# A decoder layer with expert retrieval on one core: long VectorE steps split in parts, late dots and sums placed first in the static plan

**Profiler page.** The page is one execution under the profiler, slowest core; times in us unless marked ns, Lnnn a source line. Parts: engine busy times, 40 slices in busy tenths (PEclk is TensorE's granted clock), DMA queues, the critical chain, the costliest instruction groups (busy, mean ns, idle before and its releaser), DMA issues.

```text
span 3521.9 us, 36322 instructions
## 1 busy us (share of the span) xinstructions
PE 2567.4 (73%) x11039; PEld 1250.4 (36%) x11039; DVE 2286.3 (65%) x6398; ACT 1451.4 (41%) x4069; POOL 1213.9 (34%) x1084
## 2 busy tenths in 40 slices
PE   8994766675787865885799965785786765665757
PEld 7872322231344521341355621441432312222312
DVE  4337788668755588578856687568964468443655
ACT  2222445343622245645622346646622583332222
POOL 0002344344433334233423334334433433343443
PEclk9997878987899977898899997898987877788879
DMA  5644999999999999989999999889899887998998
GB/s 186 229 142 203 394 408 420 412 403 410 415 421 410 405 376 422 379 351 421 356 382 405 395 374 420 320 331 421 349 409 373 335 327 287 367 385 366 362 421 334
DMA packets 207347, 1279.13 MB, mean 363 GB/s; under 512 B 26417, under 2 KB 42449, under 8 KB 65425
## 3 DMA queue, kind: packets, MB, share of 16 engines
q0 software_dynamic: 155520, 1128.34, 78.8%
q1 hardware_dynamic: 51632, 148.47, 11.3%
HBM read 1251.14 MB, written 20.72 MB: 361 GB/s over the span
## 4 chain that ended last, share of the span: by engine, by line
DMA 32%; PE 31%; DVE 19%; ACT 8%; issue 5%; POOL 4%; SPq 0%; DVEq 0%; ACTq 0%; POOLq 0%
DMA weights<-in_uv,eid 28%; PE yacc L1216 11%; PE bank L1015 9%; DVE weights L1746 8%; POOL weights L2107 3%; PE bank L1176 3%; PE bank L1134 2%; ACT diag L2018 2%; ACT spare L2033 1%; ACT coef L2012 1%; PE bank L1071 1%; DVE weights L1679 1%; DVE weights L1402 1%; DVE weights L1675 1%; DMA out_ik_s<-spare 1%
## 5 line engine op out<-in xcount | busy, mean ns | idle before, releaser
L2107 POOL DMA_INDIRECT weights<-in_uv,eid x1056 | 1183.5, 1121 | 2129.7 <-PE yacc L1216 1632.8
L1746 DVE CUSTOM_DVE_ANT_0 weights<-weights,xp 128x1024 f32<-128x1024 f32 x1056 | 1272.6, 1223 | 791.2 <-DMA weights<-in_uv,eid 784.0
L1216 PE MATMUL yacc<-weights,diag 128*64 128x512 f32 (+1 forms) x4224 | 1270.6, 722 | 638.9 <-ACT diag L2018 638.6
L1216 PEld LDWEIGHTS yacc<-weights,diag 128*64 128x64 f32 (+1 forms) x4224 | 303.0, 155 | 1434.0 <-ACT diag L2018 928.2
L2008 ACT ACTIVATE gl<-hv 128x2 f32<-128x2 f32 x528 | 106.9, 202 | 1319.4 <-DVE hv L1746 1318.3
L2018 ACT ACTIVATE diag<-main,coef 128x64 f32<-128x64 f32 x1024 | 300.4, 340 | 31.9 <-PE yacc L1216 15.8
L2033 ACT ACTIVATE spare<-kv,cut 128x384 bf16<-128x384 f32 (+6 forms) x224 | 252.8, 1129 | 61.8 <-DVE cut L1573 44.3
L2012 ACT ACTIVATE coef<-gl,gate 128x1 f32<-128x1 f32 x1056 | 253.4, 287 | 17.3
L1015 PE MATMUL bank<-weights 128*128 128x256 f32 (+1 forms) x896 | 195.1, 377 | 1.1 <-DVE xp L1661 1.0
L1015 PEld LDWEIGHTS bank<-weights 128*128 128x128 f32 x896 | 166.9, 194 | 23.6 <-issue 1.7
L1134 PE MATMUL bank<-weights 128*128 128x512 f32 (+1 forms) x288 | 141.7, 627 | 9.9 <-DMA weights<-in_w_out 9.9
(11 more groups left out here) (292 smaller groups left out, 2654.2 us busy)
## 6 DMA issues: line engine op xcount, KB each, us to landing
weights<-in_w_out SPq DMA_DIRECT2D x72, 512.0 KB, 11.1
weights<-in_w_in SPq DMA_DIRECT2D x26, 1024.0 KB, 5.0
weights<-in_uv,eid POOLq DMA_INDIRECT x1056, 12.1
Hb<-h_scratch SPq DMA_DIRECT2D x7, 1700.0 KB, 11.1
Hb<-in_w_in SPq DMA_DIRECT2D x22, 512.0 KB, 15.1
ahead<-in_w_in SPq DMA_DIRECT2D x20, 512.0 KB, 13.1
h_scratch<-spare SPq DMA_DIRECT2D x52, 128.0 KB, 11.1
mid<-in_w_in SPq DMA_DIRECT2D x10, 512.0 KB, 10.5
```

The lines of the kernel that those rows point to most:

```text
L1216: mm = nc.tensor.matmul(yacc[p0:p0 + W, 512 * j:512 * (j + 1)], diag[:, n % 4, 0:W], ring[:, n % RING, D + 512 * j:D + 512 * (j + 1)], sta ...
L1746: ins = V.tensor_tensor_reduce(u, u, xp[:, t % 2, s % 2 if t < TILES else 0, :], 1.0, 0.0, ALU.mult, ALU.add, hv[:, n % RING:n % RING + 1])
L2107: pool.indirect_dma_start(dst, None, table, bass.IndirectOffsetOnAxis(ap=ids, axis=0)).then_inc(s, 16)
```

**Starting point.**

| | us |
|---|---|
| median of three runs | 3518.82 |
| lowest and highest | 3516.37, 3525.71 |
| profiled execution, own time | 3523.75 |
| span of its trace | 3521.9 |
| TensorE busy | 2567.4 (73%) |
| VectorE busy | 2286.3 (65%) |
| ScalarE busy | 1451.4 (41%) |
| GpSimd (POOL) busy | 1213.9 (34%) |

**Computes.**

```python
# attention: each query keeps the 256 keys with the highest index scores
_, sel = lax.top_k(sc, topk)
return sparse_attend(q_b, ka[bidx, sel], va[bidx, sel], valid)
...
# expert retrieval: 8 heads x 16 experts for each token
eid = jnp.take_along_axis(cid, si, axis=-1)
gate = jax.nn.softmax(sv, axis=-1)
hval = jnp.einsum('thkd,td->thk', u_emb[eid], xb).astype(F32)
coef = (gate * jax.nn.gelu(hval, approximate=False)).astype(xb.dtype)
return jnp.einsum('thk,thkd->td', coef, v_emb[eid])
...
y_prompt = rms_norm(hp, final_norm_w)
```

**Modification.**

`mask` becomes four steps for prompt tiles (two counts, scan, write) and six for the decode tile, `norm` three, `finish` two; each part is a step of its own in the list, with its own planned cost. In the planner, units and sums that have been ready for 5 us or more on its clock come before every other candidate near in time. A finish can be placed before the next tile's sums have begun if that tile's experts are not chosen yet, `nT` is held back while a finish is open, and the last sums of a tile are held back while an `nT` stands in the list whose query products do not. The search of the limit keeps its 32 counts.

```diff
-        steps += [Step("mask", t, 0, "D", 1.8 + 6.6 * w if t >= 2 else 0.6, 0, 0.3)]
+            steps += [Step("mask", t, k, "D", (1.5, 0.3, 0.1, 0.1)[k] + (1.1, 1.1, 1.7, 3.0)[k] * w, 0, 0.3) for k in range(4)]
+        else:
+            steps += [Step("mask", t, 0, "D", 0.6, 0, 0.3)]
...
-        steps += [Step("mask", t, 0, "D", 18.0, 0, 0.3)]
+        steps += [Step("mask", t, k, "D", 3.5 if k != 1 else 2.6, 0, 0.3) for k in range(6)]
...
-    steps += [Step("norm", t, 0, "D", 7.0, 0, 0.3), Step("pack", t, 0, "", 0, 1, 0.0), Step("nT", t, 0, "P", 3.0, 1, 1.8)]
+    steps += [Step("norm", t, k, "D", (4.4, 1.6, 1.6)[k], 0, 0.3) for k in range(3)]
+    steps += [Step("pack", t, 0, "", 0, 1, 0.0), Step("nT", t, 0, "P", 3.0, 1, 1.8)]
...
-PERIOD, ROW, LATENCY, NEAR = 400.0, 2.62, 3.4, 0.4
+PERIOD, ROW, LATENCY, NEAR, OVERDUE = 400.0, 2.62, 3.4, 0.4, 5.0
...
+            if what == "nT" and len(kept) > len(finished):
+                continue
...
-        if t in seeded and (t, k) in weighed:
+        if t in seeded and (t, k) in weighed and (k + 1 < units(t) or turned[0] == turned[1]):
             yield "P", weighed[t, k] + 1.0, t * PERIOD + PERIOD * k / units(0), "sums"
         t = len(finished)
-        if t in kept and (t + 1 in seeded or t == TILES):
+        if t in kept and (t + 1 in seeded or t + 1 not in chosen):
             if t in rowed:
                 yield "D", rowed[t], -1e8, "finish"
+            elif t not in scaled:
+                yield "D", kept[t], (t + 1.15) * PERIOD, "finish"
             elif not blocked(("frow", t, 0)):
-                yield "P", kept[t] - 2.0, -1e8, "frow"
+                yield "P", scaled[t] - 2.0, -1e8, "frow"
...
-            _, start, _, kind = min(near, key=lambda c: c[2])
+            late = [c for c in near if c[3] in ("unit", "sums") and clock[on] - c[1] >= OVERDUE]
+            _, start, _, kind = min(late or near, key=lambda c: c[2])
```

More of the change, by code:

```diff
@@ L202, in freed_later @@
     if kind == "wffn":
-        return ("norm", name[1], 0)
+        return ("norm", name[1], 2)
     if kind == "wfin":
-        return ("finish", name[1], 0)
+        return ("finish", name[1], 1)
     return None
@@ L418, in make_schedule @@
     chosen, keyed, mixed, seeded, finished, kept = {}, {}, {}, {}, {}, {}
-    rowed = {}
+    rowed, scaled, turned = {}, {}, [0, 0]
     weighed, summed = {}, {}
@@ L506, in make_schedule @@
                 keyed[t] = end
+            turned[0] += what == "nT"
+            turned[1] += (what, part) == ("peerq", 3)
             if what == "mixT":
@@ L544, in make_schedule @@
             t = len(finished)
-            s.append(("finish", t, 0))
+            s.append(("finish", t, int(t in scaled)))
             listed.add(s[-1])
-            clock["D"] = finished[t] = start + 5.0
+            if t in scaled:
+                clock["D"] = finished[t] = start + 1.6
+            else:
+                clock["D"] = scaled[t] = start + 4.4
     return s
@@ L567, in build @@
     rope_by = [16 * (1 + max(tiles[-1] + 1 - len(EARLY_TILES), 0)) for tiles in PASSES]
+    copied_out = {e[1]: sum(o[0] == "ycopy" for o in schedule[:k]) for k, e in enumerate(schedule) if e[0] == "nT"}
     score_no = {n[1:]: k for k, n in enumerate(n for n in short if n[0] == "score")}
@@ L975, in _ @@
                             sp.dma_start(xp[NS * q:NS * (q + 1), t % 2, 0, :], xp[0:NS, t % 2, 0, :]).then_inc(packed, 16)
-                elif what == "finish":
+                elif what == "finish" and part:
                     copied(sp, ("wfin", t, 1))
@@ L1589, in mask @@
                     limit, count, step = cut[0:R, 6:7], cut[0:R, 7:8], cut[0:R, 8:9]
[L1590 to L1599, removed]
                     N = (t + 1) * P if t < TILES else SL
@@ L1602, in mask @@
                     tied, ties = (S[:, 0:N], S[:, 1024:1024 + N]) if t < TILES else (spare[0:NS, 768:768 + w], spare[0:NS, 1288:1288 + w])
-                    for c in range(0, N, w):
-                        x = a[:, c:c + w]
+                    if part == 0:
+                        link(V.scalar_tensor_tensor(limit, low, -TINIEST, low, ALU.is_le, ALU.mult))
+                        link(V.tensor_scalar(limit, limit, sign, -1.0, ALU.mult, ALU.mult))
+                        link(V.scalar_tensor_tensor(step, limit, ULP, limit, ALU.mult, ALU.add))
+                        link(V.tensor_tensor(low, limit, step, ALU.min))
+                        link(V.tensor_tensor(limit, limit, step, ALU.max))
+                        link(V.tensor_scalar(compared(t), a, limit, 0.0, ALU.is_ge, ALU.add, accum_out=count))
+                        link(V.tensor_scalar(step, count, float(TOPK), CHOSEN, ALU.is_lt, ALU.mult))
+                        link(V.scalar_tensor_tensor(limit, limit, step, low, ALU.add, ALU.max))
+                        return
+                    if part == 1:
+                        link(V.tensor_scalar(compared(t), a, limit, 0.0, ALU.is_gt, ALU.add, accum_out=count))
+                        link(V.tensor_scalar(count, count, -1.0, float(TOPK), ALU.mult, ALU.add))
+                        return
+                    c = w * (part - 2) if t == SAMPLE else 0
+                    x = a[:, c:c + w]
+                    if t == SAMPLE or part == 2:
                         link(V.tensor_scalar(tied, x, limit, None, ALU.is_equal))
@@ L1608, in mask @@
                         link(V.tensor_tensor_scan(ties, tied, tied, step if c else 0.0, ALU.add, ALU.max))
+                    if t == SAMPLE or part == 3:
                         link(V.scalar_tensor_tensor(tied, ties, count, tied, ALU.is_gt, ALU.mult))
@@ L1611, in mask @@
                         ins = V.tensor_scalar(x, tied, -BIG, None, ALU.mult)
-                        if c + w < N:
+                    if part < (5 if t == SAMPLE else 3):
+                        if t == SAMPLE:
                             link(ins)
+                        return
                     ins.then_inc(mask_ready, 1)
@@ L1653, in norm @@
                 R = rows(t)
[L1654 to L1663, removed]
+                if part == 0:
+                    inverse_rms(tiny[0:R, 2:3], h1, R).then_inc(h1_ready, 1)
+                    dve.wait_ge(h1_ready, t + 1)
+                    return
+                j = part - 1
+                b = filled(dve, ("wffn", t, j))
+                c = slice(512 * j, 512 * (j + 1))
+                for g in range(2 if t < TILES else 1):
+                    p = slice(HALF * g, HALF * (g + 1)) if t < TILES else slice(0, NS)
+                    ins = V.scalar_tensor_tensor(xp[p, t % 2, g, c], h1[p, c], tiny[p, 2:3], b[p, :], ALU.mult, ALU.mult)
+                release(ins, ("wffn", t, j))
+                if j:
+                    released(dve, ("wffn", t, 1))
             def top16(groups):
@@ L1750, in finish @@
                 R = rows(t)
-                dve.wait_ge(y_kept, t + 1)
-                link(inverse_rms(tiny[0:R, 3:4], ykeep, R))
+                if part == 0:
+                    dve.wait_ge(y_kept, t + 1)
+                    link(inverse_rms(tiny[0:R, 3:4], ykeep, R))
+                    return
                 for j in range(2):
@@ L1977, in turn_norm @@
             def turn_norm(t, part):
-                if t >= 2:
-                    act.wait_ge(y_out, 16 * (t - 1))
+                if copied_out[t]:
+                    act.wait_ge(y_out, 16 * copied_out[t])
                 n = min(rows(t), HALF)
```

**Predicted.** The prediction took the gather of expert rows as the bound, with POOL waiting on sums; 62 us from splitting plus about 8 us from the overdue rule made 70 us less: 3450 us, 8 times in 10 between 3390 and 3525.

**After the run.** The kernel now needs 1.4% more time.

| | before | after |
|---|---|---|
| median of four runs, us | 3521.09 | 3570.85 |
| lowest and highest, us | 3516.37, 3525.71 | 3564.08, 3574.50 |
| ratio, 95% interval | | 1.0139, 1.0117 to 1.0161 |
| profiled execution, own time and span, us | 3523.75, 3521.9 | 3564.08, 3562.2 |
| POOL's waits for the sums (TensorE), us | 1632.8 | 1472.5 |

The kernel became 50 us slower. The bytes moved (1279.13 MB), the instructions and VectorE's busy time (2286.3 and 2290.4 us) are practically the same; only the order of the steps differs.

What follows compares the result with a forecast made beforehand.

Steps and rivals of the forecast that it cites:

- 62 us for cutting the long VectorE steps: Masks, norms and finishes cut so dots can stand between parts: 94 us estimated loss, two thirds taken as gain, 62 us.
- 8 us for the overdue rule: Dots and sums five planned microseconds late move ahead of all else in the plan: about 8 us less.
- The 290 us of idle DMA: Gather in slices 5 to 40: about 382 GB/s against 421 GB/s when full, a shortfall worth some 290 us.
- The prediction's other side: Moved steps and held-back last sums delay next tile's expert choice: about 3600 us; slower by over 0.3% had chance 0.16.
- The other condition that the prediction blamed: Holding a tile's last sums behind its query products, with moved steps, may delay expert choice: ten microseconds at eight tiles.

**Why the prediction was wrong.**

The prediction was 3450 us, 70 us less; the kernel came out 50 us slower. The bound was named rightly for most of the span: the gather waits on buffers, and the DMA engines are full (421 GB/s) when nothing holds POOL up. The prediction was wrong on both terms of its sum: 62 us for cutting the long VectorE steps, and 8 us for the overdue rule, which places dots and sums that are 5 us late in the plan ahead of all else (a dot multiplies a gathered expert row with its token, a sum adds the weighted row up and frees its buffer).

**The main cause of the slower time is the overdue rule.** Added to the kernel before, with the steps whole, it took 3578.09 us, 1.46% more (1.23 to 1.69%). Switched off in the changed kernel, it left 3524.44 us, a ratio of 1.0002. The rule was forecast to bring 8 us. It puts late dots and sums ahead of the next tiles' fronts (attention) and backs (from the output projection on), and the last step of a back is the choice of that tile's experts, without which POOL cannot issue a single gather for it. Three choices came late: POOL stood still for 57.5, 41.1 and 74.0 us, 172.6 us together. Against the changed kernel without the rule, its waits for the sums fell by 123.5 us (1596.0 to 1472.5) and those for the choice rose by 172.5 us (312.5 to 485.0); the difference, 49 us, is near the 46 us between the two medians (3570.85 and 3524.44). So the rule did quicken the gathers, as meant, and paid back more than it took.

**The term that failed first was the 62 us for the splitting; no gain was measured.** With the steps split, the change's other conditions kept and the rule off, the ratio to the kernel before was 1.0002 (0.9986 to 1.0017); the split without these conditions was not tried. The term reckoned that dots would stand between the parts, and that the idle DMA time in front of each long step was lost for good. The first half fails in the list itself: without the rule, no dot stands between the parts of the masks of tiles 4 to 8, because the next part is due earlier, and only 16 of all 50 gaps hold dots. Cutting a step makes a gap; something must choose to use it. The second half fails where dots were placed into the gaps on purpose, 42 of the 50: the stall behind tile 6's mask went from 173 to 363 GB/s over 17 us, worth 7.7 us, and yet the kernel was only 0.14% faster (0.03 to 0.26%), some 5 us. The gathers were 22.6 us ahead at the start of tile 6 and 7.7 us ahead at the start of tile 8, the decode tile. In between, POOL's queue holds the gathers of the decode tile's cache pages, and from 2749 to 3181 us these came within 6 us of their times without the dots (one of them at 2958.75 against 2958.70 us): POOL, ahead of time, waited 28.2 us for that one in place of 11.2. All waits for pages grew from 160 to 186 us. So by these traces the decode tile's front set the pace in that stretch, a wait that the sum does not have; this is read from the times, not isolated, and what sets that front's pace stays open.

**The 290 us of idle DMA were no reserve that one step could draw on.** The same VectorE and TensorE steps must be done before the next choice; a dot that goes first pushes one of them back. With the rule lapsing in the plan from unit 24 of a tile's 64 until the next choice is made, there was no late choice, and still the time was 3541.99 us, 0.42% above the kernel before (0.26 to 0.58%). The same page gather of the decode tile came 19 us later there, and the expert gathers behind it with it.

**The way to a slower time was named, but judged unlikely.** The prediction's other side was a late choice of experts, at ten microseconds for each of eight tiles. The trace had the evidence for more weight: the choices of tiles 5, 6 and 8 were ready only 20, 28 and 69 us before they were needed. That POOL had waited for a choice only once was read as slack; the size of that slack was not part of the sum. A short lead alone does not tell which choice will be late, though: tile 3's lead was 20 us as well, and it stayed in time. The other condition that the prediction blamed, the holding back of last sums behind query products, was not tried alone. With it in force and the rule off, POOL waited for a choice only at the start of the program, so it is not the cause by itself.

**Which half of the rule?** With dots alone first the ratio was 1.0008, with sums alone first 1.0062, with both 1.0139; only with both did long waits for the choice appear. With sums alone the same page gather of the decode tile came 21 us later than with the rule off (2979.6 against 2958.7 us), and the decode tile's first expert gather 20 us later, so the 17 us go with a later front of the decode tile; why that front is later stays open.

**What to carry to other kernels.**

That a wait occurs only once in a trace does not show that the other handovers have slack; measure the lead of each (ready against needed) before speeding up one side, since work that is put first takes the lead away from both ends. Splitting a long step in a static plan does nothing until the plan's choice between the parts prefers something else, so look in the list for what stands in the gap. Idle time of a bound engine that sits beside work due anyway is often only moved by reordering: count it as a gain only when the lead at a later handover has grown. And look at what else stands in the same in-order queue: a lead won ahead of work that keeps its own time ends as a longer wait for that work.

**What the runs showed of the hardware.**

The random gathers of 8 KB rows kept the DMA engines at 420 to 422 GB/s for whole slices, with one core in use; in none of the eight traces did a slice go above 422 GB/s. In the Trainium skill, "DMA: Bandwidth & Descriptors", section "Measured (HBM→SBUF, 128 partitions, SWDGE, issued from GpSimd)", the largest transfer in the table, 16 MB, is given 425 GB/s with the pair's other core idle; the traces here agree, with 421 GB/s for gathers of 1 MB that follow one another.

In one hole the work at the handover also ran at the lower clock. In the third hole of the kernel after, TensorE did 64 matmuls of the query products with nothing else to do (windows; in the stretch ahead of them it had been busy for 6.5 of 16 us):

```profile
3400.00:3416.00 16.00, 6.48 (x41) 3.49 (x40) 11.30 (x41) 1.92 (x5) 0.00 (x0) 0.78 0.19 57
3416.00:3430.00 14.00, 13.86 (x64) 13.73 (x64) 0.00 (x0) 0.05 (x2) 0.00 (x0) 0.50 0.00 0
```

The granted clock was 0.50, the 1.2 GHz level, and the 64 matmuls, whose weight loads fill the time (13.73 us), took 13.86 us. A block of 64 for tile 0, with the same weight loads and 128 moving columns in place of 32, took 7.31 us, 237 us into the span of the kernel before, where the granted clock was 1.00, the 2.4 GHz level (TensorE's timelines, before and after):

```profile
237.11 7.31 PE L1176 MATMUL bank<-weights 128*128 128x128 f32 x64
```

```profile
3416.06 13.86 PE L1190 MATMUL bank<-weights 128*128 128x32 f32 x64 [8.46 <-ACT weights L2011]
```

Two such blocks lie in the hole of 74 us (13.86 and 13.84 us), so by estimate from these rows some 13 us of it would not have been needed at the upper level; that was not run.
